# Feed-forward weights: low halves made by VectorE only

**Profiler page.** The page is one execution under the profiler, slowest core; times in us unless marked ns, Lnnn a source line. Parts: engine busy times, 40 slices in busy tenths (PEclk is TensorE's granted clock), DMA queues, the critical chain, the costliest instruction groups (busy, mean ns, idle before and its releaser), DMA issues.

```text
span 2344.1 us, 33568 instructions
## 1 busy us (share of the span) xinstructions
PE 2027.1 (86%) x12810; PEld 1691.0 (72%) x12810; DVE 1600.4 (68%) x2810; ACT 851.8 (36%) x1342; POOL 806.9 (34%) x543
## 2 busy tenths in 40 slices
PE   7999986999999999999989979998976666666666
PEld 6999975999989997599989879997922222222222
DVE  6775876886666756253238997754797878788765
ACT  3444454444444433354434334544422121121211
POOL 1444102444114441033431002403755444555541
PEclk7999998999999997599999999999988888888888
DMA  7779752677647683035453434442499999999996
GB/s 313 275 271 352 296 190 73 229 292 258 238 156 282 260 297 146 0 140 184 157 185 135 153 126 172 171 180 90 173 423 421 421 422 421 421 422 422 421 422 275
DMA packets 88246, 602.72 MB, mean 257 GB/s; under 512 B 9715, under 2 KB 11027, under 8 KB 21052
## 3 DMA queue, kind: packets, MB, share of 16 engines
q1 hardware_dynamic: 37340, 243.49, 28.6%
q0 software_dynamic: 36864, 268.45, 27.6%
q10 hardware_dynamic: 13920, 89.15, 10.1%
HBM read 597.86 MB, written 3.16 MB: 256 GB/s over the span
## 4 chain that ended last, share of the span: by engine, by line
PE 59%; DMA 23%; DVE 13%; issue 2%; ACT 2%; POOL 1%; ACTq 0%; DVEq 0%; SPq 0%; POOLq 0%
PE ps L740 43%; DMA row_pair<-in_peer_uv,mod_ring 22%; PE ps L771 6%; PE ps L1086 3%; DVE w_lo L1525 2%; DVE work L1831 2%; DVE SQ L1831 2%; PE ps L893 1%; PE ps L897 1%; PE ps L809 1%; DVE row_pair L2018 1%; DMA first_more<-in_ada 1%; DVE work L1590 1%; DVE root L1580 1%; PE ps L909 1%
## 5 line engine op out<-in xcount | busy, mean ns | idle before, releaser
L740 PE MATMUL ps<-HH,w_hi 128*128 128x256 f32 x2208 | 634.6, 287 | 24.2 <-DVE w_lo L1525 23.4
L740 PE MATMUL ps<-HL,w_hi 128*128 128x256 f32 x2208 | 629.6, 285 | 0.0
L740 PE MATMUL ps<-HH,w_lo 128*128 128x256 f32 x2208 | 629.4, 285 | 0.0
L1086 PE MATMUL ps<-row_pair,diag 128*128 128x512 f32 x768 | 433.2, 725 | 200.9 <-ACT diag L1492 200.9
L1108 ACT ACTIVATE w_hi<-raw 128x2048 fp32r<-128x2048 f32 (+1 forms) x248 | 438.6, 1770 | 302.6 <-PE ps L740 237.5
L1525 DVE TENSOR_TENSOR w_lo<-raw,w_hi 128x2048 fp32r<-128x2048 f32 (+1 forms) x182 | 395.9, 2176 | 200.7 <-ACT w_hi L1108 200.4
L1086 PEld LDWEIGHTS ps<-row_pair,diag 128*128 128x128 f32 x768 | 173.1, 233 | 460.4 <-ACT diag L1492 251.7
L740 PEld LDWEIGHTS ps<-HH,w_hi 128*128 128x128 f32 x2208 | 428.9, 194 | 27.4 <-DVE w_lo L1525 26.5
L740 PEld LDWEIGHTS ps<-HL,w_hi 128*128 128x128 f32 x2208 | 429.0, 194 | 0.0
L740 PEld LDWEIGHTS ps<-HH,w_lo 128*128 128x128 f32 x2208 | 428.7, 194 | 0.0
L708 POOL DMA_INDIRECT row_pair<-in_peer_uv,mod_ring x256 | 321.5, 1256 | 302.6 <-PE ps L1086 261.9
(11 more groups left out here) (253 smaller groups left out, 3012.8 us busy)
## 6 DMA issues: line engine op xcount, KB each, us to landing
raw<-in_f_in SPq DMA_DIRECT2D x88, 1024.0 KB, 4.9
mod_ring<-in_ada ACTq DMA_DIRECT2D x74, 1024.0 KB, 6.5
raw<-in_f_out SPq DMA_DIRECT2D x64, 704.0 KB, 5.1
raw<-in_mix_a SPq DMA_DIRECT2D x16, 1024.0 KB, 4.9
raw<-in_mix_g SPq DMA_DIRECT2D x8, 1024.0 KB, 5.3
raw<-in_pq SPq DMA_DIRECT2D x8, 1024.0 KB, 4.9
first<-in_ada ACTq DMA_DIRECT2D x4, 1024.0 KB, 10.9
raw<-in_a_q SPq DMA_DIRECT2D x4, 1024.0 KB, 6.9
```

Of the source, the lines that this page charges most:

```text
L740: ins = mm(out_, ops[1] if left else ops[0], ops[0] if left else ops[1], start=(first and k == k0 and n == 0), stop=(last and k == k1 - 1 ...
L1086: last = mm(ps[:, 2 * t + c, :], diag[:, d, :], row_v(k)[:, c * 512:(c + 1) * 512], start=False, stop=False)
```

**Starting point.**

| | before |
|---|---|
| median of 3 runs | 2345.59 us (2344.99 to 2348.78) |
| the profiled execution | 2345.91 us, span 2344.1 us |
| PE busy | 2027.1 us (86%) |
| DVE busy | 1600.4 us (68%) |
| ACT busy | 851.8 us (36%) |
| POOL busy | 806.9 us (34%) |
| w_lo on VectorE, L1525 | 182 times, 395.9 us, mean 2176 ns |
| w_lo on Pool, L599 | 66 times, 267.8 us, mean 4057 ns |
| modulation, L1550 | 216 times on mod_ring, 216.8 us; least 731, median 743, longest 4573 ns |
| chain that ended last | PE 59%, DMA 23%, DVE 13% |

**Task.**

```python
def swiglu(h, w_in, w_out):
    g, u = jnp.split(h @ w_in, 2, axis=-1)
    return (jax.nn.silu(g) * u) @ w_out

for layer in range(2):
    mod = c_act @ ada_w[layer] + ada_b[layer]
    sh1, sc1, g1, sh2, sc2, g2, sh3, sc3, g3 = jnp.split(mod, 9, axis=-1)
    h = modulate(rms_norm(x, norm_g[layer, 0]), sh1, sc1)
    x = x + 0.5 * g1[:, None, :] * swiglu(h, ffn_w_in[layer, 0], ffn_w_out[layer, 0])
    ...
    h = modulate(rms_norm(x, norm_g[layer, 2]), sh3, sc3)
    x = x + 0.5 * g3[:, None, :] * swiglu(h, ffn_w_in[layer, 1], ffn_w_out[layer, 1])
```

**Modification.**

`low_engine` says which engine makes the low half of tile t of a matrix ("p" is Pool, "v" VectorE); all counts and waits are derived from it. Two of its rules go. Tiles 2, 5, 8, ... of the first matrices (7 of 22) and the odd tiles of the second (8 of 16) go to VectorE, 60 tiles in all. VectorE's program had a call of `split` at each of these places already, which did nothing where the tile was Pool's. Pool keeps the last six tiles of the matrix pq.

```diff
     if name == "pq":
         return "p" if t >= 2 else "v"
-    if name.endswith("_in"):
-        return "p" if t % 3 == 2 else "v"
-    if name[0] == "f":
-        return "p" if t % 2 else "v"
     return "v"
```

**After the run.** The kernel needs nearly the same time, 0.42% less.

The kernel after takes 2336.97 us (median of 6 runs, 2335.14 to 2339.64), the kernel before in the same session 2346.39 us (2344.99 to 2350.38): ratio 0.9958, 95% interval 0.9946 to 0.9969, so 7 to 13 us less.

The account below looks back on a forecast made before the run. The prediction took TensorE to set the time through the feed-forwards (busy 186.9 of 190 us). Gains at three starts, 2.2 + 1.7 + 0.4 = 4.3 us, gave 2345.6 - 4.3 = 2341.3 us, range 2337.0 to 2346.5.

Parts of the forecast that it names:

- That nothing reaches the path in a steady slot of VectorE: Feed-forwards: removed stretching, about 2 us, pays for the added split; TensorE needs the low half one or two tiles later.
- That Pool's low halves stretch VectorE's operations: Feed-forwards: beside a Pool low half, four accumulating steps of 2.72 us took 4.45, and f_neg on 16 rows 4.73.
- The waits at the starts: Sums of the modulation come sooner: about 1.7 of 1.9 us at the first feed-forward, 2.2 of 3.2 at the third.
- The second feed-forward, 0.4 us: Start of the second feed-forward, where the sum of the modulation comes late: a gain of 0.4 us.
- Sum: 2.2 + 1.7 + 0.4 = 4.3 us: Gains at the starts of the third, first and second feed-forwards, added up as the whole gain of 4.3 us.

**Why the prediction was partly right, and where it fell short.**

The prediction said 2341.3 us, 4.3 us less, from shorter waits for the sums of the modulation at the starts of three feed-forwards. It was 2336.97 us, 9.4 us less, just below the lower end of the stated range (2337.0). The direction and the place were right, the size was half.

The feed-forwards are f00, f01, f10 and f11, in the order of time. A sum of the modulation is a few matmuls in the midst of the first matrix of a feed-forward, for which VectorE must have accumulated the columns first. The times of stretches below are from the start of a matmul to the start of a later one, the same two in each trace.

- **That nothing reaches the path in a steady slot of VectorE.** It held for the added work: with all low halves on VectorE, the rest of f00 and of f10 behind their starts took 170.77 and 170.29 us before and after, to the hundredth. In f01 the path was reached, but as a gain (below).
- **That Pool's low halves stretch VectorE's operations.** It held. Steps on the modulation fell from 216.8 to 169.1 us. With all low halves on VectorE and an unused subtraction of the same size back on Pool, VectorE's low half of 2.28 us took 6.70 us beside Pool's 4.66 us, and the kernel took 2403.71 us against 2346.55 us before. The Trainium skill's page "SBUF — State Buffer", section "Who interferes with whom", says that a VectorE instruction with two inputs in SBUF contends with a Pool instruction that reads SBUF, and that the port pair they share is an exclusive lock; the trace agrees, VectorE's operation ended 2.14 us behind Pool's, about its own length. One size was off: the prediction took a series of four accumulating steps for 2.72 us where nothing holds it, and after the change it takes 3.2 us.
- **The waits at the starts.** Predicted 1.7 us of 1.9 at f00 and 2.2 us of 3.2 at f10; measured 1.6 (1.9 to 0.3) and 2.1 (3.2 to 1.1). These two terms were right.
- **The second feed-forward, 0.4 us.** Mis-sized: the first matrix of f01 took 104.84 us before and 102.76 after, 2.1 us. The listed waits there were only 0.5 us in all. Yet at three of the six sums in it the first matmul of the sum began 0.45 to 0.65 us behind the one before it, against 0.12 us after, and a smaller delay stood at the others; the four accumulating steps ahead of them took 5.6 to 7.0 us beside Pool, and 3.2 us after.
- **The step that failed: "Sum: 2.2 + 1.7 + 0.4 = 4.3 us".** It priced a wait of TensorE at its own length. Before, each of the two long waits was followed by about 7 us at the granted clock 0.5 (1.2 GHz), 11 or 12 matmuls in 2 us where there are 19 at 2.4 GHz. The 40 matmuls from the sum in f00 on took 7.66 us before and 4.86 us after, 2.8 us; the start of f10 gained 5.23 us, of which the wait is 2.1 and the remaining 3.1 us nearly all clock. The missed term is thus about 5.9 us, more than the whole forecast. The Trainium skill's page "TensorE: Matmul & The Clock Gate", section "What's actually happening", says that the clock is halved by default and that activity releases it; the traces agree in that both slow stretches stood behind idle time. How long a wait must be they don't tell: waits of 1.9, 2.6, 3.2, 3.5 and 5.1 us at the starts were followed by the half clock, one of 1.6 us in f00 and one of 1.1 us in f10 were not, but with the subtraction back on Pool one of 1.0 us, 4 us behind one of 1.4 us, was.

The main cause of the outcome: Pool's low halves of the first matrices held VectorE's operations, which made the sums of the modulation late at the starts of f00 and f10 and in f01. TensorE got back 4.64 + 2.08 + 5.23 = 11.95 us there: by the terms above 1.6 + 2.1 us of waits at the starts, 2.1 us in f01 and 5.9 us of clock make 11.7. With the low halves of the first matrices alone moved, the kernel took 2337.39 us, the whole gain; with those of the second matrices alone 2346.45 us, none. With nothing moved but the first sum of each pass one tile later in the program, it took 2339.55 us, but 4.68 us of that gain came from attention, so it is no clean test.

About 4 us of the 11.95 was lost again elsewhere: the profiled spans differ by 7.9 us, and the attention behind f10 (+1.13 us) and the stretch before the cross attention (+1.61 us) ran longer, without a changed instruction in them. These two are 2.7 us of it, and the granted clock was lower there: 0.79 against 0.88 over 14 us at the end of that attention, and 0.64 against 0.72 over 24 us ahead of the cross attention, with TensorE busy as long. Why the clock fell for longer there was not tried.

The half of the gain that is the clock rests on the windows of the traces and on the times of the matmuls behind the waits; no run changed the clock alone.

**What to carry to other kernels.**

Price a wait of TensorE in a dense stretch from the granted clock in the windows behind it, not from the list of waits: here two waits, 5.1 us together, cost about another 5.9 us. When VectorE and Pool share subtractions of operands in SBUF, look for operations of VectorE far longer than the shortest of their kind (4.7 us on 16 rows, 7.0 us for a series of 3.2 us); a faster engine with more work can be the better owner of all of it, provided that it still has idle time. Judge that in the place where something waits, not by the share: 60 moved operations gave nothing in 32 of the cases.

**What the runs showed of the hardware that was not expected.**

- VectorE's and Pool's subtractions of 2048 columns did not overlap: 6.70 us on VectorE beside 4.66 us on Pool, 2.28 us alone. Even one of a single column waited 4.57 us for the end of Pool's.
- A wait of 1.9 us of TensorE was followed by a stretch of 7 us at 1.2 GHz, while one of 1.6 us in another run had none behind it. In the run with the subtraction back on Pool, waits of 1.4 and 1.0 us, 4 us apart, were followed by 3 us of it at 87 us, and waits of 1.4 and 1.1 us at 144 us by none.
- The same attention took 4.7 us less over 304 matmuls when the kernel before had only its first sums of the modulation one tile later, with a granted clock of 0.56 against 0.50 between 940 and 970 us.
